# Prompt attention: one of every step's transposed groups copied out of PSUM by VectorE instead of ScalarE

## The edit

The second group of each step that has one (48 of the 64 steps) is copied by VectorE, right after it has taken the step's first maximum and before it scales. ScalarE keeps the first, third and fourth groups. The semaphore of the copies becomes two, one for each engine, and TensorE waits for both counts.

```diff
-        turned, copied = s("turned"), s("copied")
+        turned, copied_act, copied_dve = s("turned"), s("copied_act"), s("copied_dve")
...
+        on_dve = [n - first_group[k] == 1 for n, (k, _, _) in enumerate(groups)]
+
+        def wait_copied(eng, n):
+
+            by_dve = sum(on_dve[:n])
+            eng.wait_ge(copied_act, n - by_dve)
+            if by_dve:
+                eng.wait_ge(copied_dve, by_dve)
...
                     if n >= 2:
-                        pe.wait_ge(copied, n - 1)
+                        wait_copied(pe, n - 1)
...
                 if part == 0:
-                    pe.wait_ge(copied, first_group[(grp + 1) * R])
+                    wait_copied(pe, first_group[(grp + 1) * R])
...
                         _, a, b = groups[n]
+                        if on_dve[n]:
+                            continue
                         act.wait_ge(turned, n + 1)
...
-                                       ps[:, 4 + n % 2, 0:(b - a) * P].rearrange("p (a n) -> p a n", n=P), ACT.Copy).then_inc(copied, 1)
+                                       ps[:, 4 + n % 2, 0:(b - a) * P].rearrange("p (a n) -> p a n", n=P), ACT.Copy).then_inc(copied_act, 1)
...
+            def copy_turned(t):
+                for n in range(first_group[t], first_group[t + 1]):
+                    if on_dve[n]:
+                        _, a, b = groups[n]
+                        dve.wait_ge(turned, n + 1)
+                        if t % R == 0 and t // R >= 2:
+                            dve.wait_ge(out_made, t // R - 1)
+                        dve.tensor_copy(pT[(t // R) % 2][:, a:b, t % R, :],
+                                        ps[:, 4 + n % 2, 0:(b - a) * P].rearrange("p (a n) -> p a n", n=P)).then_inc(copied_dve, 1)
...
+                if k >= 2:
+                    copy_turned(k - 2)
                 if 1 <= k <= len(steps):
```

## What the kernel has to compute

```python
o_cmp, p = cmp_attend(nq, kc, vc, pos_p)          # softmax over 16 compressed blocks
idx, ok = select_blocks(p, pos_p)
o_sel = sel_prompt(nq, sk, sv, idx, ok)           # softmax over the selected blocks
o_win = window_prompt(nq, wk, wv)                 # softmax over the last 512 keys
o = gates[..., 0:1] * o_cmp + gates[..., 1:2] * o_sel + gates[..., 2:3] * o_win
```

## Where the time went without the edit

| | us |
|---|---|
| median of 3 runs | 1960.27 (1956.03 to 1960.77) |
| profiled execution, its own time | 1966.03 |
| its span in the trace | 1964.4 |
| ScalarE copies of line 1541, 152 of them, busy | 76.3 |
| ScalarE waiting ahead of them | 50.7 |
| TensorE transposes of line 1475, busy / waiting | 77.8 / 10.9 |

### Profiler output for the unedited kernel

The page is one execution under the profiler, slowest core; times in us unless marked ns, Lnnn a source line. Parts: engine busy times, 40 slices in busy tenths (PEclk is TensorE's granted clock), DMA queues, the critical chain, the costliest instruction groups (busy, mean ns, idle before and its releaser), DMA issues. The chain is left out here.

```text
span 1964.4 us, 30986 instructions
## 1 busy us (share of the span) xinstructions
PE 1747.3 (89%) x11577; PEld 1541.2 (78%) x11577; DVE 812.6 (41%) x1567; ACT 590.7 (30%) x1246; POOL 171.9 (9%) x249
## 2 busy tenths in 40 slices
PE   3999999993998589999969759999999999999993
PEld 3989998993854455555559639999999999999992
DVE  4556532221135266667652573322322332233227
ACT  5222332210001166666542333211321231023211
POOL 1000000004432200000000150000000000000220
PEclk8999999996988699999989859999999999999996
DMA  7111111219764300000031031111111111111122
GB/s 266 49 44 45 41 37 39 55 44 217 188 183 135 108 1 1 1 1 1 1 130 42 1 119 53 43 43 44 52 43 43 43 53 43 43 43 53 43 97 87
DMA packets 171923, 126.33 MB, mean 64 GB/s; under 512 B 12101, under 2 KB 162970, under 8 KB 171378
## 3 DMA queue, kind: packets, MB, share of 16 engines
q1 hardware_dynamic: 140034, 88.63, 15.4%
q0 software_dynamic: 8752, 25.93, 4.3%
q10 hardware_dynamic: 23040, 10.50, 2.1%
HBM read 112.74 MB, written 16.47 MB: 66 GB/s over the span
## 5 line engine op out<-in xcount | busy, mean ns | idle before, releaser
L222 PE MATMUL psum<-act_hi,whi 128*128 128x344 f32 x1608 | 523.4, 326 | 26.2 <-DVE wlo L254 26.2
L222 PE MATMUL psum<-act_lo,whi 128*128 128x344 f32 x1608 | 516.2, 321 | 0.0
L222 PE MATMUL psum<-act_hi,wlo 128*128 128x344 f32 x1608 | 516.0, 321 | 0.0
L222 PEld LDWEIGHTS psum<-act_hi,whi 128*128 128x128 f32 x1608 | 304.5, 189 | 35.1 <-issue 30.2
L222 PEld LDWEIGHTS psum<-act_lo,whi 128*128 128x128 f32 x1608 | 304.4, 189 | 0.4
L222 PEld LDWEIGHTS psum<-act_hi,wlo 128*128 128x128 f32 x1608 | 304.5, 189 | 0.0
L222 PE MATMUL psum<-hidden_hi,whi 128*128 128x344 f32 x768 | 248.8, 324 | 11.4 <-DVE hidden_lo L1960 11.4
L222 PE MATMUL psum<-hidden_lo,whi 128*128 128x344 f32 x768 | 247.8, 323 | 0.0
L222 PE MATMUL psum<-hidden_hi,wlo 128*128 128x344 f32 x768 | 247.7, 322 | 0.0
L249 ACT ACTIVATE whi<-wraw 128x1024 fp32r<-128x1024 f32 x99 | 104.4, 1055 | 274.7 <-PE psum L222 254.8
L254 DVE TENSOR_TENSOR wlo<-wraw,whi 128x1024 fp32r<-128x1024 f32 x99 | 121.2, 1224 | 115.6 <-ACT whi L249 114.5
(11 more groups left out here) (346 smaller groups left out, 2178.3 us busy)
## 6 DMA issues: line engine op xcount, KB each, us to landing
wraw<-in_w_up SPq DMA_DIRECT2D x32, 512.0 KB, 4.1
wraw<-in_w_down SPq DMA_DIRECT2D x32, 512.0 KB, 3.9
wraw<-in_w_in SPq DMA_DIRECT2D x27, 512.0 KB, 3.8
h_features<-mixed_then_h SPq DMA_DIRECT2D x8, 516.0 KB, 2.6
h_again<-h_features SPq DMA_DIRECT2D x1, 4128.0 KB, 13.4
x_rows<-in_x_prompt SPq DMA_DIRECT2D x4, 1024.0 KB, 9.6
dec_pages<-in_cache_sel_k SPq DMA_DIRECT2D x64, 64.0 KB, 2.9
dec_pages<-in_cache_sel_v SPq DMA_DIRECT2D x64, 64.0 KB, 3.1
```

Source lines behind the costliest of these rows:

```text
L222: last = pe.matmul(out, w[:, kt, :], x[:, kt, :], start=(kt == 0 and n == 0), stop=(kt == KT - 1 and n == 2))
```

## Forecast, written ahead of the run

TensorE was taken to bound most of the prompt attention, with VectorE becoming the limit in short steps. Losses of 1.5 to 3 and 4 to 5 us, together some 6 over 1960.3, gave 1966 us, between 1957 and 1974.

## Timing with the edit

The edit cost 0.56% of the run time.

| | median us | lowest to highest | runs |
|---|---|---|---|
| before, measured beside the change | 1958.72 | 1955.67 to 1962.37 | 6 |
| changed kernel | 1968.83 | 1961.56 to 1979.69 | 6 |
| before, second measurement | 1960.70 | 1955.20 to 1967.84 | 13 |
| changed kernel, second measurement | 1968.75 | 1961.92 to 1974.20 | 10 |

The ratio is 1.0056 with an interval of 1.0035 to 1.0078, and 1.0039 (1.0018 to 1.0060) the second time: by the medians the change costs 8 to 10 us, by the intervals 4 to 15.

A forecast was written before the change was run, and what follows sets the result against it.

The forecast's parts named there:

- some 6 us: Whole kernel: the losses of long and short steps together, over 1960.3 us.
- relieving ScalarE gains nothing: Long steps: TensorE's 0.25 us wait before the third group is for the first group's copy, which stays on ScalarE.
- the way by which the forecast could have failed: Short steps: exponential starts 0.5 us earlier, freeing score banks, 16 times 0.5 us, giving 1952 us; chance of faster 0.10.
- nearly 27 us: ScalarE: the work taken off it by moving 48 copies at 0.54 us each.
- The price of the copy: VectorE: 0.69 us each, like its other copy of 512 columns out of PSUM, about 31 us more in all.
- Long steps (blocks 7 to 4), 1.5 to 3 us: Query blocks 7 to 4: nothing won, most of VectorE's delay absorbed, block 7 waits more; 1.5 to 3 us lost.
- 0.2 us for a step: Block 7: the fourth group waits for a VectorE copy behind a maximum of over 1 us, 0.2 us in 8 steps.
- VectorE's wait of 0.42 us ahead of the window maximum: Long steps: this waiting absorbs most of the copy's 0.69 us, and TensorE still has output products to do.
- Short steps (blocks 3 and 2), 4 to 5 us: Blocks 3 and 2: 0.3 us for 8 steps, 0.15 us for 8, and 1 us more; 4 to 5 us lost.
- 1 us at the change of pace: Short steps: a loss of 1 us at the change of pace, beside the losses for each step.
- VectorE's time in a short step is the limit: Short steps: VectorE does nearly 2.8 us in a 3.6 us step, so another 0.69 us makes it the limit.

## Afterwards

### Why the prediction was right, and where it was not

The main cause: VectorE's copy was put ahead of its window maximum. On that maximum hang ScalarE's window and compressed exponentials, and on those TensorE's next window scores. With the change in blocks 3 and 2 alone the two blocks took 4.7 us more than before; with the same copies placed behind the maxima, 0.85 us. In all, blocks 7 to 2 became 7.8 us longer, in two traces of each kernel, beside 8 to 10 us by the medians; 2.1 us of them come from block 7, in part by another way, TensorE's wait for the copy itself. The forecast was 1966 us, the two measured medians were 1968.8 us. Its own terms, 1.5 to 3 us and 4 to 5 us, add up to 5.5 to 8, so "some 6 us" stood near their low end. Point by point:

- *That relieving ScalarE gains nothing* held. With the second groups transposed but copied by nobody, so that the 48 copies were left out, the kernel took 1958.88 us against 1959.41, a ratio of 0.9995 (0.9980 to 1.0011). This also rules out the way by which the forecast could have failed, that ScalarE's exponential starts 0.5 us earlier, TensorE goes on sooner and the kernel gets faster. In a step of block 3 of the changed kernel it does start earlier, 1.10 us after the start of the first maximum, against 1.59 us before the change, but TensorE waits for the exponentials behind it. The amount moved was off: "nearly 27 us" at 0.54 us a copy were to leave ScalarE, and its busy time fell by 22.0 us (590.7 to 568.7). The 0.54 us are half of a pair that runs back to back in 1.08 us; a copy that stands alone takes 0.60 us, so the second of a pair saves only 0.48.
- *The price of the copy*, 0.69 us, read from another copy of 512 columns, was 0.687 us, and 0.420 us for 256 columns. The 48 copies add up to 30.9 us, as the forecast's 31; VectorE's busy time rose by 26.2 us (812.6 to 838.8), as neighbouring instructions overlap in the trace. The Trainium skill ("VectorE: DVE Perf Modes", section "The TRN2 errata") gives VectorE 120 cycles plus one for each element, without a faster mode, at 0.96 GHz from PSUM to SBUF; for 512 and 256 elements that is an estimate of 0.658 and 0.392 us, and the trace has 4% and 7% more.
- *Long steps (blocks 7 to 4), 1.5 to 3 us*: the last five steps of block 7 and blocks 6 to 4 lost 3.1 us, more than forecast. The forecast let the fourth group of block 7 wait for a VectorE copy that stands behind a long maximum. That mechanism was right and its 0.2 us for a step too small: 2.1 us for five steps are 0.42, near 1.1 in the first two of them together and 0.3 to 0.4 in each of the last three. With one more VectorE operation of the same length in the same place, whose result nobody waits for, and all copies left to ScalarE, the five steps took 0.5 to 0.6 us more than before, all in the first two; the other 1.6 us come with the hand-over. TensorE's waits for VectorE's copies in these steps add up to 1.0 us. A row in which it shows, a timeline of the changed kernel in block 7:

```profile
706.55 1.22 DVE L1622 TENSOR_REDUCE att_columns<-psum 128x1 f32<-128x1024 f32 x1 [0.81 <-PE psum L1452]
...
707.69 0.68 DVE L1607 COPY att_pT<-psum 128x512 f32<-128x512 f32 x1
...
708.52 0.30 PE L1484 MATMUL psum<-const,att_p 128*128 128x128 f32 x1 [0.22 <-DVE att_pT L1607]
```

  The copy stands behind a maximum of 1.22 us, and TensorE's last transpose waits 0.22 us for it. In blocks 6 to 4 the forecast had VectorE's wait of 0.42 us ahead of the window maximum take up most of the delay; so it did, and they lost 0.6, 0.2 and 0.2 us.
- *Short steps (blocks 3 and 2), 4 to 5 us*: 4.7 us, 3.3 in block 3 and 1.4 in block 2. The total is right and its make-up partly not, so that it fits is in part luck. Block 2 was forecast at 1.2 us, and its 1.4 us are all idle time of TensorE ahead of window scores: 0.70 us where it had no wait, and 1.74 us where it had 1.03. Block 3 was forecast at 2.4 us, and "1 us at the change of pace" shows nowhere: the first two steps of block 3 kept their length. The loss is not spread over the steps either. Of block 3's 3.3 us two steps in which VectorE also adds output halves have 0.7 us each, and 1.95 stand in the two steps behind the one in which VectorE also splits the next queries (L1584), which was missed. The changed kernel:

```profile
886.84 0.68 DVE L1607 COPY att_pT<-psum 128x512 f32<-128x512 f32 x1
...
888.91 1.40 DVE L1584 TENSOR_TENSOR att_q_split<-nqT,att_q_split 64x512 fp32r<-64x512 f32 x2
...
890.24 0.68 DVE L1648 TENSOR_REDUCE att_columns<-psum 128x1 f32<-128x512 f32 x1
...
891.06 0.69 ACT L1572 ACTIVATE att_p<-psum,att_columns 128x512 f32<-128x512 f32 x1 [3.27 <-DVE att_columns L1649]
...
892.16 0.50 PE L1439 MATMUL psum<-win_kT_hi,att_q_split 128*128 128x512 f32 x1 [1.29 <-ACT att_p_cmp L1574]
```

  and the same step before the change:

```profile
890.40 1.40 DVE L1573 TENSOR_TENSOR att_q_split<-nqT,att_q_split 64x512 fp32r<-64x512 f32 x2
...
891.73 0.68 DVE L1625 TENSOR_REDUCE att_columns<-psum 128x1 f32<-128x512 f32 x1
...
892.55 0.69 ACT L1561 ACTIVATE att_p<-psum,att_columns 128x512 f32<-128x512 f32 x1 [2.04 <-DVE att_columns L1626]
...
893.66 0.50 PE L1430 MATMUL psum<-win_kT_hi,att_q_split 128*128 128x512 f32 x1
```

  Copy and split together stand ahead of the window maximum; ScalarE waits 3.27 us instead of 2.04, and TensorE, which had no wait there, idles 1.29 us. With the added VectorE operation in place of the copies it idled 1.03 us.
- *That VectorE's time in a short step is the limit* was put too broadly. It was read from the last step of block 3, which is 3.5 us long (the forecast has 3.6) and the shortest of the block; its eight steps take 3.5 to 5.6 us, 4.5 in the mean. With the same copies in blocks 3 and 2 placed behind the two later maxima, both blocks together took 0.85 us more than before, where the copy ahead of the scaling costs 4.7 us. TensorE's waits for the compressed exponential, 1.29, 0.70 and 1.74 us, were gone. VectorE had the time; it was asked for it at the wrong moment.
- *The clock* was in no step of the forecast. After the 1.29 us of idle time the granted clock of TensorE falls for a while, here by stretches of 6 us in the first trace of the changed kernel, then in the second:

```profile
886.00:892.00 6.00, 4.87 (x29) 2.56 (x27) 5.84 (x14) 2.30 (x7) 0.00 (x0) 1.00 0.00 0
892.00:898.00 6.00, 5.84 (x26) 3.76 (x27) 3.33 (x10) 2.92 (x10) 0.00 (x0) 0.72 0.01 3
...
892.00:898.00 6.00, 4.85 (x20) 2.89 (x20) 4.00 (x11) 3.45 (x12) 0.00 (x0) 0.76 0.01 3
898.00:904.00 6.00, 6.00 (x33) 3.51 (x32) 3.81 (x10) 3.58 (x10) 0.00 (x0) 0.96 0.00 1
```

  The two steps around it took 10.77 us, and 9.19 us with the added VectorE operation and a full clock: up to 1.6 us of block 3's 3.3 go with the clock. In all three traces in which TensorE idled 1.3 us in this step the clock fell; with 1.03 us, or no wait, it did not, in five traces. But 1.74 us of idle time in block 2 brought no fall. That the idle time brings the fall is likely, and not shown.

Of the 7.8 us, 3.2 are thus the plain time on VectorE ahead of the maximum (what the added operation costs), 1.6 the hand-over in block 7, up to 1.6 the low clock in block 3, and the last 1.4 the wait for the transposes and the rest of the hand-over, by subtraction. Between these 7.8 us and the 10.1 us of the first measurement lie 2.3 us that the traces don't place; its interval (7 to 15 us) holds both. A lower mean clock goes with some of it: by a straight line through the 35 runs of the kernel before (1.4 us for each 0.001 of mean clock), the changed kernel's 16 runs lie an estimated 7.2 to 7.5 us above the kernel before at equal mean clock. The fall in block 3 is in that mean too, so this does not close the account.

### What to carry to other kernels

Moving work to an engine that is a third idle can still cost, by what its place in the program puts behind it (4.7 us or 0.85 us here for the same copies): ask first which result of that engine the others wait for, and put the new work behind that one. Relieving an engine that waits for others in every step may gain nothing: here it lost 22 us of work and the kernel's time stayed. And compare the lengths of matching stretches in two traces, not two spans, when the clock moves the spans by more than the change does.

### What the runs showed of the hardware

How long an execution takes goes with the granted clock even where nothing differs in the program: over 35 runs of the kernel before the mean clock went from 0.943 at 1955.4 us to 0.935 at 1967.8 us, and the same two blocks took 50.35 and 56.42 us in its two traces. The lowest stretch of 6 us stood at 0.50, which is 1.2 of 2.4 GHz; the Trainium skill ("TensorE: Matmul & The Clock Gate", section "What's actually happening") names 1.2 and 2.4 GHz as the two states of the clock that one sees, and the trace agrees: the stretch of the changed kernel that shows 0.72 stood at 1.00 from 892.0 to 893.9 us and at 0.50 from 894.2 to 897.0 us. In blocks 6 to 2 the lengths repeated within 0.03 us from one execution of a kernel to the next.
